# Half of the down-projection's weight remainder computed on GpSimd instead of VectorE

### Which function is being tuned?

```
h   = y + concat(gmlp, stick_breaking_attention) @ w_out
x   = rmsnorm(h)                        # 544 tokens x 1024
# router: top-1 of 4 groups, top-2 of 4 experts in it -> combine[token, 16]
hg  = einsum('nd,edf->nef', x, w_gate)  # 16 experts, 1024 -> 256
hu  = einsum('nd,edf->nef', x, w_up)
a   = silu(hg) * hu * combine
y   = h + einsum('nef,efd->nd', a, w_down)   # 256 -> 1024
```

### What was edited?

In each expert GpSimd subtracts columns 1024 to 2047 of the down unit, VectorE columns 0 to 1023. GpSimd's operation stands between its gather of expert i+2 and its store of expert i-2. TensorE's down product and the loads that reuse such a buffer also wait for GpSimd's count. Ahead of the first expert GpSimd subtracts units 1 and 2 whole, which VectorE did before; VectorE now waits for all three, and TensorE waits for both halves of the tokens at once.

```diff
@@ sync engine: loads
+                    if not isinstance(r, int):
+                        if m % 3 == 1:
+                            sp_.wait_ge(m_lo_pool, (E + 1) * r - 4 + m // 3)
...
+                    sp_.wait_ge(m_lo_pool, (E + 1) * r + i - 3)
+                    sp_.sem_inc(sp_tick, 1)
                     down_unit(i - 1, m + 1, 3 * b + 1)
...
@@ GpSimd
             def moe_gathers(r):
                 s0, u0 = E * r, 3 * E * r
+                for m in range(1 if isinstance(r, int) else 0, 3):
+                    pool.wait_ge(m_hi, u0 + m + 1)
+                    pool.sem_inc(pool_tick, 1)
+                    pool.tensor_tensor(wlo[SPLIT_OF[m]][:, :], eraw[m][:, :], whi[SPLIT_OF[m]][:, :].bitcast(F32), ALU.subtract)\
+                        .then_inc(m_lo, 1)
+                pool.sem_inc(m_lo_pool, 1)
...
+                def lo(i, j, a):
...
+                    pool.wait_ge(m_hi, u0 + m + 1)
+                    pool.sem_inc(pool_tick, 1)
+                    pool.tensor_tensor(wlo[split][:, D:2 * D], eraw[slot][:, D:2 * D], whi[split][:, D:2 * D].bitcast(F32),
+                                       ALU.subtract).then_inc(m_lo_pool, 1)
...
                     if not (isinstance(i, int) and i >= E - 2):
                         gather(i + 2, p)
+                    if not (isinstance(i, int) and i == 0):
+                        lo(i, j, a)
                     if not (isinstance(i, int) and i < 2):
                         store(i - 2, p)
...
+                lo(E, 0, 0)
                 store(E - 2, 0)
@@ VectorE
-                def lo(m3, slot, unit):
+                def lo(m3, slot, unit, n=UNIT):
 
                     dve.wait_ge(m_hi, unit + 1)
-                    dve.tensor_tensor(wlo[SPLIT_OF[m3]][:, :], eraw[slot][:, :], whi[SPLIT_OF[m3]][:, :].bitcast(F32),
+                    dve.tensor_tensor(wlo[SPLIT_OF[m3]][:, 0:n], eraw[slot][:, 0:n], whi[SPLIT_OF[m3]][:, 0:n].bitcast(F32),
                                       ALU.subtract).then_inc(m_lo, 1)
...
-                        lo(1, unit_at(i, 2, j, a)[0], u0 + 3 * i + 1)
+                        lo(1, unit_at(i, 2, j, a)[0], u0 + 3 * i + 1, UNIT // 2)
                         act_lo(i - 1, 1 - p)
                     if not first:
-                        lo(2, unit_at(i, 3, j, a)[0], u0 + 3 * i + 2)
+                        lo(2, unit_at(i, 3, j, a)[0], u0 + 3 * i + 2, UNIT // 2 if last else UNIT)
...
-                if isinstance(r, int):
-                    dve.wait_ge(m_lo, 1)
-                else:
-                    lo(0, 0, u0)
-                lo(1, 1, u0 + 1)
+                dve.wait_ge(m_lo, u0 + 3)
                 tokens_lo(0, 0)
-                lo(2, 2, u0 + 2)
@@ TensorE
-                    pe.wait_ge(xsT_lo_ok, 2 * s + half + 1)
                     if half == 0:
+                        pe.wait_ge(xsT_lo_ok, 2 * s + 2)
...
                     pe.wait_ge(aT_lo_ok, s + 1)
                     pe.wait_ge(m_lo, unit + 1)
+                    pe.wait_ge(m_lo_pool, (E + 1) * r + i + 2)
```

More of the change, by code:

```diff
@@ L234, in trunk_step @@
         m_ld = [sem(f"m_ld{i}") for i in range(NRAW)]
-        m_hi, m_lo, m_used = sem("m_hi"), sem("m_lo"), sem("m_used")
+        m_hi, m_lo, m_lo_pool, m_used = sem("m_hi"), sem("m_lo"), sem("m_lo_pool"), sem("m_used")
         xs_ld = [sem(f"xs_ld{i}") for i in range(2)]
@@ L435, in first @@
                     i = (m + 1) // 3
+                    if not isinstance(r, int):
+                        if m % 3 == 1:
+                            sp_.wait_ge(m_lo_pool, (E + 1) * r - 4 + m // 3)
+                            sp_.sem_inc(sp_tick, 1)
+                        elif m == NRAW - 1:
+                            sp_.wait_ge(m_lo_pool, (E + 1) * r)
+                            sp_.sem_inc(sp_tick, 1)
                     if m < 2:
@@ L467, in moe_loads @@
                 gate_up_unit(E - 1, 1, 3 * E - 3, NRAW - 3)
+                sp_.wait_ge(m_lo_pool, (E + 1) * r + E - 4)
+                sp_.sem_inc(sp_tick, 1)
                 down_unit(E - 2, 3 * E - 2, NRAW - 2)
@@ L596, in gather @@
                                             bass.IndirectOffsetOnAxis(ap=idx_cur[p][:, 0:1], axis=0)).then_inc(xs_ld[p], 16)
+                def lo(i, j, a):
+                    m = 3 * i + 1 if not (isinstance(i, int) and i == E) else 3 * E - 1
+                    slot = unit_at(i, 2, j, a)[0] if not (isinstance(i, int) and i == E) else (3 * E - 1) % NRAW
+                    split = SPLIT_OF[1] if not (isinstance(i, int) and i == E) else SPLIT_OF[2]
+                    pool.wait_ge(m_hi, u0 + m + 1)
+                    pool.sem_inc(pool_tick, 1)
+                    pool.tensor_tensor(wlo[split][:, D:2 * D], eraw[slot][:, D:2 * D], whi[split][:, D:2 * D].bitcast(F32),
+                                       ALU.subtract).then_inc(m_lo_pool, 1)
                 def store(i, p):
```

### What does the profiler show before the change?

One profiled execution on the slowest core, in us unless ns is written; L12 is line 12 of the kernel. 1 busy time (PEld: TensorE's weight loads), 2 busy tenths in 40 slices (PEclk: granted clock), 3 DMA queues, 4 the chain that ended last, 5 costly groups with the idle time before them and its releaser, 6 DMA issues. The chain is left out here.

```text
span 507.6 us, 7171 instructions
## 1 busy us (share of the span) xinstructions
PE 439.1 (86%) x2569; PEld 327.9 (65%) x2569; DVE 300.4 (59%) x444; ACT 251.4 (50%) x360; POOL 101.9 (20%) x161
## 2 busy tenths in 40 slices
PE   5999999999889899999999961799999999989300
PEld 4777777787667576666777851577777777756200
DVE  3525642445442646654240838689999999978136
ACT  4565332462435535654114541467887878766100
POOL 1374000422400000001000801312222223200070
PEclk9999999999989999999999995799999999999855
DMA  8953222212333000001398394889999999996277
GB/s 257 219 197 137 88 85 84 83 49 80 121 89 138 34 2 1 1 0 42 101 358 289 133 350 139 254 282 309 342 317 354 341 316 364 326 341 251 67 251 277
DMA packets 63443, 94.76 MB, mean 187 GB/s; under 512 B 10592, under 2 KB 43360, under 8 KB 63408
## 3 DMA queue, kind: packets, MB, share of 16 engines
q1 hardware_dynamic: 54336, 69.87, 42.7%
q0 software_dynamic: 5088, 17.89, 10.9%
q10 hardware_dynamic: 3984, 6.56, 3.6%
HBM read 81.27 MB, written 13.04 MB: 186 GB/s over the span
## 5 line engine op out<-in xcount | busy, mean ns | idle before, releaser
L1318 DVE TENSOR_TENSOR wlo<-raw,whi 128x2048 fp32r<-128x2048 f32 x47 | 107.4, 2286 | 14.2 <-ACT whi L887 14.1
L1440 PE MATMUL bank<-whi,xT_hi 128*128 128x512 f32 x224 | 92.8, 414 | 2.7 <-DVE wlo L985 2.1
L887 ACT ACTIVATE whi<-raw 128x2048 fp32r<-128x2048 f32 x45 | 86.2, 1915 | 12.9 <-PE bank L1442 4.8
L1441 PE MATMUL bank<-wlo,xT_hi 128*128 128x512 f32 x224 | 90.0, 402 | 0.0
L1442 PE MATMUL bank<-whi,xT_lo 128*128 128x512 f32 x224 | 89.8, 401 | 0.0
L1440 PE MATMUL bank<-whi,xsT_hi 128*96 128x512 f32 x128 | 52.2, 408 | 4.2 <-DVE xsT_lo L1324 3.9
L1440 PEld LDWEIGHTS bank<-whi,xT_hi 128*128 128x128 f32 x224 | 43.0, 192 | 14.3 <-issue 3.9
L1441 PE MATMUL bank<-wlo,xsT_hi 128*96 128x512 f32 x128 | 50.9, 398 | 0.0
L1442 PE MATMUL bank<-whi,xsT_lo 128*96 128x512 f32 x128 | 50.7, 396 | 0.0
L1442 PEld LDWEIGHTS bank<-whi,xT_lo 128*128 128x128 f32 x224 | 42.9, 192 | 10.5
L1441 PEld LDWEIGHTS bank<-wlo,xT_hi 128*128 128x128 f32 x224 | 43.0, 192 | 9.1
(11 more groups left out here) (221 smaller groups left out, 701.0 us busy)
## 6 DMA issues: line engine op xcount, KB each, us to landing
raw<-in_w_gate_dram SPq DMA_DIRECT2D x32, 512.0 KB, 6.0
raw<-in_w_up_dram SPq DMA_DIRECT2D x32, 512.0 KB, 7.7
raw<-in_w_down_dram SPq DMA_DIRECT2D x32, 512.0 KB, 6.9
raw<-in_w_in_dram SPq DMA_DIRECT2D x9, 1024.0 KB, 5.2
expert_rows<-yout POOLq DMA_DIRECT2D x16, 384.0 KB, 6.4
raw<-in_w_out_dram SPq DMA_DIRECT2D x4, 1024.0 KB, 6.0
x_sb<-in_x_prompt_dram SPq DMA_DIRECT2D x8, 256.0 KB, 5.8
normed_tokens<-xn ACTq DMA_DIRECT2D x4, 512.0 KB, 2.7
```

What stands on the lines that cost most here:

```text
L887: act.activation(whi[SPLIT_OF[m3]][:, :], eraw[slot][:, :], ACT.Copy).then_inc(m_hi, 1)
L1318: dve.tensor_tensor(wlo[SPLIT_OF[m3]][:, :], eraw[slot][:, :], whi[SPLIT_OF[m3]][:, :].bitcast(F32), ALU.subtract).then_inc(m_lo, 1)
L1440: pe.matmul(acc, x_hi, w_hi, start=start, stop=False)
L1441: pe.matmul(acc, x_hi, w_lo, start=False, stop=False)
```

### How long did it take before?

| | before |
|---|---|
| median of three runs | 512.19 us |
| the profiled execution's own time | 509.24 us |
| its span in the profile | 507.6 us |
| TensorE busy | 439.1 us (86%) |
| VectorE busy | 300.4 us (59%) |
| ScalarE busy | 251.4 us (50%) |
| GpSimd busy | 101.9 us (20%) |
| all weight subtracts on VectorE in the expert stage (L1318) | 107.4 us, 47 of 2286 ns |

### What was predicted before the run?

The prediction took VectorE, with almost no slack, to set the expert stage's pace, TensorE being full too. From 512.2 us it added 13 in the stage and 5 ahead of it: 530 us, range 517 to 544.

### Did it help?

New time over old: 1.0115, so slower.

The changed kernel takes 518.41 us (median of four runs, 517.83 to 521.62), the kernel before 513.56 us (median of four, 509.24 to 515.53): a ratio of 1.0115, with a 95% interval of 1.0077 to 1.0155. It is slower by 1.15%, or 5.9 us; the two medians by themselves lie 4.9 us apart.

The account below looks back on a forecast made before the run.

Parts of the forecast that it names:

- this step, at 5 us: Ahead of the expert stage: VectorE's last normalise waits up to 5 us for GpSimd's whole units; 5 us added altogether.
- Its two smaller terms: Ahead of the expert stage: router's small chain meets GpSimd's second unit; earlier split of first weights returns about 1 us.
- the pace of the experts: Expert stage: GpSimd's half holds up VectorE, 0.9 us per expert after slack, 14 us over 15 experts.
- these late loads: End of the expert stage: slower use of weights spares 1 to 2 us of late weight loads.
- The term of the sum that stood at 13 us: Expert stage: 14 us of slower experts, with 1 to 2 us of late weight loads spared; entered as 13 us.
- The general reading: VectorE and GpSimd: they seem to exclude each other when VectorE reads only SBUF; 0.3 us of overlap taken.

### Why was the prediction wrong?

The forecast was slower, 530 us with a range of 517 to 544. The kernel is slower, but by 5.9 us (ratio 1.0115, interval 1.0077 to 1.0155) and not by 18: 518.41 us lies at the lower edge of the range. It is within 2%, an outcome that had been given 0.17; slower by over 2% had 0.78.

**The main cause of the measured loss** is at the entry to the expert stage, not in it. With both changes there undone, so that only GpSimd's half in each expert was left, the ratio to the kernel before was 0.9977 (interval 0.9940 to 1.0014), against 1.0115 with them: 1.4%, or 7.1 us. Each ratio is to runs of the kernel before that stood beside it.

The larger of the two is that GpSimd subtracts two whole weight units there, the first from 0.06 us ahead of VectorE's last normalise. That takes 5.53 us instead of 1.27, the router behind it writes the slot table at 316.20 us instead of 312.14, and all experts start later. With these two subtracts back on VectorE the ratio fell from 1.0115 to 1.0049, 3.4 us; with TensorE's token wait also as before, it fell from 1.0094 to 0.9977, 6.0 us. The prediction had this step, at 5 us, and the step held. Its two smaller terms are not seen: the table is late by 4.06 us, no more than the normalise (4.26), so the router chain did not lose more to the second unit. And the earlier subtracts gave nothing back: with the token wait as before, the first expert's matmuls started 8.2 us behind the table (324.42 against 316.24), before the change 8.0 (320.10 against 312.14).

**A second part was not in the sum at all.** TensorE now waits for both halves of the tokens before its first matmul of an expert. The prediction did not weigh this line of the diff. Put alone into the kernel before, it cost 0.57% (interval 0.16 to 0.98%), with the steady pace unchanged: the first expert starts 0.59 us later, the clock granted to TensorE from 320 to 330 us is 0.66 of full speed instead of 0.82, and the second expert starts 1.9 us later. Undone in the changed kernel it moved the ratio from 1.0115 to 1.0094, within the intervals; undone where the two units were already back, from 1.0049 to 0.9977. So the wait is worth 1 to 4 us and the two units 3 to 6, and the intervals, 0.4% to either side, are too wide to say whether the two losses simply add.

**The step that failed is the pace of the experts.** The prediction had GpSimd's half (taken as 2.6 us) hold up VectorE by 2.3 us in each expert, against 1.14 us of work taken off: 0.9 us per expert, 14 us in all. The traces show otherwise on three counts.

- Who waits for whom. GpSimd's row starts first, while VectorE copies rows out of PSUM, but VectorE's own half runs at its normal 1.21 us, and GpSimd's ends 2.25 us after it. GpSimd's row lasts 3.8 us, and VectorE loses only 0.9 us, on the subtract behind. VectorE ends with 18.0 busy us in 20, less than before (19.3), and is not the limit.
- What sets the pace. Not the work of VectorE, but waits of TensorE for low parts. With the token wait as before the change, all of the loss stood in front of the down product, whose first matmul started 0.10 us after GpSimd's half had ended. The rows read as a loop of 9.59 us against TensorE's own 9.16: down frees its buffer, ScalarE makes the next high part, VectorE's half and then GpSimd's follow, down starts. In the changed kernel most of the loss stood ahead of the next expert's gate and up, which wait for both token halves. Either way it is 0.44 us per expert, half of what was forecast. That the loop sets the pace is argued from the rows; no run changed it alone.
- What the pace is worth. Next to nothing here. The expert stage is fed by weight loads that do not keep up with 9.16 us per expert: buffers filled ahead hide that until about 440 us, and then the kernel before waits (rows of two late experts 12.4 us apart, ScalarE waiting 8.1 us for loads). The prediction named these late loads, at 1 to 2 us; they were worth about 7. With later units loaded only by half, the kernel before fell from 513.06 to 504.78 us, and the kernel that keeps only GpSimd's half stood at 511.25: the slower pace then costs 6.5 us (5.7 by the ratios). With all weights loaded that same kernel took 510.43 us against 512.80 before (ratio 0.9977, interval 0.9940 to 1.0014), so the 5.7 us of 13 slower experts were given back. The term of the sum that stood at 13 us measured -1.2 us, with an interval of -3.1 to +0.7. The changed kernel with only the fast pace restored was not run; with every expert 4 us later and no wait for a load in its trace, the pace may be worth something there.

The general reading, that VectorE operations with two SBUF inputs and GpSimd's exclude each other, held: 5.53 us against 1.27. The Trainium skill, SBUF — State Buffer, "Who interferes with whom", states that a VectorE instruction with two SBUF inputs contends with a GpSimd instruction that reads SBUF. It adds that issue order decides who blocks. The normalise agrees with this: started 0.06 us behind GpSimd's subtract, it was delayed by 4.26 of the latter's 4.50 us. By the starts of their rows the half units do not agree, and the measurement stands: GpSimd's row starts at 386.36 us and VectorE's half at 386.68, and VectorE's was the one that ran, as in the 13 other experts looked at. The copy out of PSUM in front of it, which ends at 386.76, may be why; this was not tried.

### What carries over to other kernels?

Ask of a stage what feeds it before pricing its pace: count how long prefetched buffers hide a shortage, and look at the last few iterations by themselves, since a pace won in the middle can be given back there (here the 5.7 us of 13 experts). Work moved to an idle engine cost most here where the engine that it holds up was on a serial path (the last normalise and the router, 4 us), so price it there first, even when the idle engine looks free. And price every wait in a diff, also one that merely merges two: at the entry to this stage 0.6 us of waiting became 1.9 us by the second expert in the kernel before, with a lower clock in between.

### What did the runs show of the hardware?

- A GpSimd subtract of 128x2048 takes 4.50 us, less than four quarters of 1.28 us (5.1 us): by the two, an estimate of 2.1 ns per column and 0.2 us for each instruction.
- A one-column GpSimd copy takes 0.18 us alone and 1.70 us when it is issued under a stretched VectorE subtract; it ends as that subtract does.
- VectorE operations with one input in PSUM ran beside GpSimd's at their own length: 0.34 us for the activation's low part at 387.81 us, beside GpSimd's half, and 0.35 us in the kernel before.
- After the wait ahead of the second expert (matmul starts 2.27 us apart) the changed kernel's TensorE came back at the 1.2 GHz level, with matmuls 0.43 us apart. With the two units back on VectorE (2.28 us apart) two matmuls came at the usual distance, and then the clock fell: 0.51 granted from 332 to 334 us. In the kernel before and in the one with the token wait put back (1.81 us apart in both) it stayed at 2.4 GHz, with 0.23 us. These are single profiled executions.
